# Two norms between an expert layer and the next block: one combined scale, the residual scaled on ScalarE, one weight chunk in two halves of the tokens

### What does this kernel compute?

```python
def rms_norm(x, g):                       # rmsnorm of block 2 is the same
    y = x * lax.rsqrt(jnp.mean(x * x, axis=-1, keepdims=True) + 1e-6)
    return y * g
...
x = x + gt2 * expert_choice_ffn(h, ...)   # end of block 1
x = rms_norm(x, g_final)                  # the residual of block 2
...
h = rmsnorm(x, mix_norm_g[l])             # block 2, l = 0 and 1
u = jnp.einsum("bsd,de->bse", h, w_in)
x = x + mixing_layer(...)
```

### What does the change do?

The gain `gfin_b` is multiplied onto the unscaled tile into `xn`, on VectorE for tiles 0 and 1 and on GpSimd for tiles 2 and 3. ScalarE takes one sum of `x` and one of `xn`; the root of the second with a bias made from the first gives one scale for both norms, and the turns read `xn`. The residual `x` is later written by ScalarE as `xn` times the first norm's reciprocal. TensorE multiplies the early half of the tokens with chunk 1 before it turns to the late half of chunk 0 (layer 0 only). The copies of two constants move behind this work.

```diff
 # GpSimd
                     remainder(m, raw[m % RAW], w_hi, w_lo)
+                    if l + m == 0:
+                        for t in (2, 3):
+                            pool.wait_ge(sem("x_added"), (PAIRS - 1) * 8 + 2 * t + 2)
+                            pool.tensor_tensor(xn[:, t, :], x[:, t, :], gfin_b[:], ALU.mult).then_inc(sem("x_tile"), 1)
 # ScalarE
-            copy(ident_r[:], ident[:])
-            copy(causal_r[:], causal[:]).then_inc(step["mask_parts"], 1)
...
+            def moe_sum(t):
+                act.wait_ge(sem("x_added"), (PAIRS - 1) * 8 + 2 * t + 2)
+                act.drain()
+                act.activation(sq_junk[:], x[:, t, :], ACT.Square, accum_out=ss[:, 4 + t:5 + t])
+                act.drain()
+                act.activation(rms[:, 8 + t:9 + t], ss[:, 4 + t:5 + t], ACT.Identity, scale=EPS / DM, bias=eps_col[:, 2:3])
+            def both_norms(t):
+                act.wait_ge(sem("x_tile"), TT + t + 1)
+                act.activation(sq_junk[:], xn[:, t, :], ACT.Square, accum_out=ss[:, t:t + 1])
+                act.drain()
+                act.activation(rms[:, t:t + 1], ss[:, t:t + 1], ACT.Sqrt, scale=1.0 / DM, bias=rms[:, 8 + t:9 + t])\
+                    .then_inc(sem("rms_ready"), 1)
             split(0)
+            for t in range(2):
+                moe_sum(t)
+                both_norms(t)
+            tile_hi(0, 0)
+            moe_sum(2)
+            both_norms(2)
+            tile_hi(0, 1)
+            split(1)
+            moe_sum(3)
+            both_norms(3)
+            act.activation(rms[:, 4:8], ss[:, 4:8], ACT.Sqrt, scale=1.0 / DM, bias=eps_col[:, 0:1]).then_inc(sem("moe_rms"), 1)
+            tile_hi(0, 2)
+            tile_hi(0, 3)
             for t in range(TT):
-                act.wait_ge(sem("x_added"), (PAIRS - 1) * 8 + 2 * t + 2)
-                act.drain()
-                tile_rms(4 + t, t, "moe_rms")
-                if t:
-                    tile_sum(0, t - 1)
-                if t >= 2:
-                    tile_hi(0, t - 2)
-            tile_sum(0, TT - 1)
-            tile_hi(0, TT - 2)
-            split(1)
-            tile_hi(0, TT - 1)
+                act.activation(x[:, t, :], xn[:, t, :], ACT.Copy, scale=rstd[:, 4 + t:5 + t])
+            copy(ident_r[:], ident[:])
+            copy(causal_r[:], causal[:]).then_inc(step["mask_parts"], 1)
 # TensorE
-            def first_projection(l, b):
-                parts_ready(pe, M_IN, l)
+            def first_projection(l, b, j=0):
+                parts_ready(pe, M_IN + j, l)
                 tiles_ready(l * 2, 2)
-                blocks2(bank[b], M_IN, b, tokens=early)
+                blocks2(bank[2 * j + b], M_IN + j, b, tokens=early)
...  (turn_tile reads (x if n else xn))
                 first_projection(l, 1)
+                if l == 0:
+                    for b in range(2):
+                        first_projection(l, b, 1)
                 tiles_ready(l * 2, TT)
                 for j in range(2):
                     parts_ready(pe, m + j, l)
                     for b in range(2):
-                        blocks2(bank[2 * j + b], m + j, b, before=j > b, tokens=every if j else late)\
+                        blocks2(bank[2 * j + b], m + j, b, before=j > b, tokens=every if j and l else late)\
                             .then_inc(sem("proj_done"), 1)
 # VectorE
-            def moe_scaled(t):
-                dve.wait_ge(sem("moe_rms"), t + 1)
-                dve.reciprocal(rstd[:, 4 + t:5 + t], rms[:, 4 + t:5 + t])
-                dve.drain()
-                stt(x[:, t, :], x[:, t, :], rstd[:, 4 + t:5 + t], gfin_b[:], ALU.mult, ALU.mult)
-                dve.drain().then_inc(sem("x_tile"), 1)
-            for t in range(TT):
+            def last_scattered(t):
                 for piece in (2 * t, 2 * t + 1):
                     add_scattered(PAIRS - 1, piece, bank[piece % 4][:])
-                if t:
-                    moe_scaled(t - 1)
-                if t >= 2:
-                    make_diag(0, t - 2)
-                if t == 3:
-                    take_tile(0, 0)
-                    tile_lo(0, 0)
-            moe_scaled(3)
-            make_diag(0, 2)
+            for t in range(2):
+                last_scattered(t)
+                dve.drain()
+                tt(xn[:, t, :], x[:, t, :], gfin_b[:], ALU.mult).then_inc(sem("x_tile"), 1)
+            make_diag(0, 0)
+            last_scattered(2)
+            take_tile(0, 0)
+            make_diag(0, 1)
+            last_scattered(3)
+            tile_lo(0, 0)
             take_tile(0, 1)
             tile_lo(0, 1)
+            make_diag(0, 2)
+            take_tile(0, 2)
             make_diag(0, 3)
-            for t in (2, 3):
-                take_tile(0, t)
-                tile_lo(0, t)
+            dve.wait_ge(sem("moe_rms"), 1)
+            dve.reciprocal(rstd[:, 4:8], rms[:, 4:8])
+            tile_lo(0, 2)
+            take_tile(0, 3)
+            tile_lo(0, 3)
```

More of the change, by code:

```diff
@@ L115, in build @@
         sin = everything("sin", [P, 8, 32])
-        eps_col = everything("eps_col", [P, 2])
+        eps_col = everything("eps_col", [P, 3])
         ss = everything("ss", [P, 16])
@@ L2063, in turn_tile @@
                 for k in range(KD):
-                    last = mm(bank[b0 + k // 4][:, k % 4 * P:(k % 4 + 1) * P], x[:, t, k * P:(k + 1) * P], diag[:, t, :],
+                    last = mm(bank[b0 + k // 4][:, k % 4 * P:(k % 4 + 1) * P], (x if n else xn)[:, t, k * P:(k + 1) * P], diag[:, t, :],
                               start=True, stop=True)
@@ L2297, in _ @@
             dve.memset(eps_col[:, 1:2], LN_EPS)
+            dve.memset(eps_col[:, 2:3], EPS * EPS)
             dve.drain().then_inc(step["eps_ready"], 1)
```

### What did one profiled run look like?

How to read it: one execution, slowest core, us unless ns; L and a number is a source line. 1 busy time by engine, 2 the same in 40 slices (tenths; PEclk the granted TensorE clock), 3 DMA queues, 4 the chain that set the end, 5 groups by cost and what they waited for, 6 DMA issues and landing times.

```text
span 2705.5 us, 35632 instructions
## 1 busy us (share of the span) xinstructions
PE 2639.9 (98%) x14540; PEld 1979.1 (73%) x14540; DVE 1005.3 (37%) x1837; ACT 832.5 (31%) x1460; POOL 801.9 (30%) x643
## 2 busy tenths in 40 slices
PE   7999999999999999999999899999999999999998
PEld 4777777886558885544453797988888987988887
DVE  3656566623432153222121696300011786200012
ACT  3444444423433241000000427322223336322222
POOL 2222223320114430000000342344455433444453
PEclk9999999999999999999999899999999999999999
DMA  7122222001104229999999321232222221233221
GB/s 276 53 65 71 77 74 62 31 26 61 46 30 141 94 80 372 426 427 426 426 427 425 121 86 47 79 94 94 95 98 88 94 79 48 78 95 106 96 94 47
DMA packets 189046, 382.41 MB, mean 141 GB/s; under 512 B 11889, under 2 KB 146933, under 8 KB 163317
## 3 DMA queue, kind: packets, MB, share of 16 engines
q1 hardware_dynamic: 187712, 379.59, 37.8%
q10 hardware_dynamic: 1205, 0.99, 0.1%
HBM read 378.46 MB, written 2.10 MB: 141 GB/s over the span
## 4 chain that ended last, share of the span: by engine, by line
PE 89%; DVE 4%; ACT 3%; DMA 1%; issue 1%; SPq 1%; DVEq 1%; POOL 0%; ACTq 0%
PE bank L1684 14%; PE bank L1689 14%; PE bank L1688 14%; PE bank L1974 12%; PE bank L1452 5%; PE bank L1921 2%; PE bank L1486 2%; PE bank L1548 2%; PE bank L1557 1%; PE bank L1738 1%; PE bank L1561 1%; PE bank L1467 1%; DMA place<-in_w_down 1%; PE bank L1755 1%; PE bank L1660 1%
## 5 line engine op out<-in xcount | busy, mean ns | idle before, releaser
L755 POOL TENSOR_TENSOR w_lo<-ring,w_hi 128x512 fp32r<-128x512 f32 x384 | 521.6, 1390 | 671.5 <-ACT w_hi L805 671.5
L805 ACT ACTIVATE w_hi<-ring 128x2048 fp32r<-128x2048 f32 x96 | 184.0, 1917 | 622.9 <-PE bank L1684 622.9
L1684 PE MATMUL bank<-hT_hi,w_hi 128*128 128x512 f32 (+1 forms) x928 | 352.7, 380 | 3.4 <-DVE conv_acc L2913 1.6
L1689 PE MATMUL bank<-hT_hi,w_lo 128*128 128x512 f32 (+1 forms) x928 | 347.8, 375 | 0.0
L1688 PE MATMUL bank<-hT_lo,w_hi 128*128 128x512 f32 (+1 forms) x928 | 347.6, 375 | 0.0
L1684 PEld LDWEIGHTS bank<-hT_hi,w_hi 128*128 128x128 f32 x928 | 174.8, 188 | 35.4 <-DVE hT_lo L2815 2.0
L1689 PEld LDWEIGHTS bank<-hT_hi,w_lo 128*128 128x128 f32 x928 | 174.7, 188 | 31.7
L1688 PEld LDWEIGHTS bank<-hT_lo,w_hi 128*128 128x128 f32 x928 | 174.9, 188 | 30.6 <-issue 1.0
L3006 DVE TENSOR_TENSOR ffn_hT<-ffn_sg,bank 128x512 f32<-128x512 f32 x44 | 30.3, 688 | 414.8 <-PE bank L1689 414.8
L755 POOL TENSOR_TENSOR w_lo_m<-ring,w_hi_m 128x512 fp32r<-128x512 f32 x64 | 82.4, 1320 | 302.3 <-ACT w_hi_m L805 302.3
L1452 PE MATMUL bank<-hT,head_w 128*128 128x512 f32 x336 | 156.9, 593 | 0.0
(11 more groups left out here) (525 smaller groups left out, 5239.7 us busy)
## 6 DMA issues: line engine op xcount, KB each, us to landing
ring<-in_w_gate SPq DMA_DIRECT2D x56, 1024.0 KB, 7.7
ring<-in_w_down SPq DMA_DIRECT2D x52, 1024.0 KB, 7.8
ring<-in_w_up SPq DMA_DIRECT2D x46, 1024.0 KB, 8.6
place<-in_w_up SPq DMA_DIRECT2D x40, 1024.0 KB, 18.3
place<-in_w_down SPq DMA_DIRECT2D x34, 1024.0 KB, 24.9
ring<-in_w_in SPq DMA_DIRECT2D x33, 1024.0 KB, 5.2
place<-in_w_gate SPq DMA_DIRECT2D x30, 1024.0 KB, 23.9
head_w<-in_w_in SPq DMA_DIRECT2D x32, 512.0 KB, 4.9
```

The costliest lines, as they stand in the source:

```text
L755: last = pool.tensor_tensor(w_lo[m % 2][:, cs], src[:, cs], w_hi[m % 2][:, cs].bitcast(F32), ALU.subtract)
L805: return act.activation(dst, src, ACT.Copy)
L1684: first = mm(dst, a[0], b[0], start=start, stop=False)
L1689: return mm(dst, a[1], b[0], start=False, stop=stop)
```

### How long did it take before?

| what | value |
|---|---|
| median of three runs | 2708.47 us (2707.21 to 2708.78) |
| span of the profiled execution | 2705.5 us |
| mean granted TensorE clock, share of full speed | 0.996 |
| TensorE matmul busy | 2639.9 us (98%) |
| VectorE, ScalarE, GpSimd busy | 1005.3, 832.5, 801.9 us |
| stretch 1500 to 1505 us | TensorE busy 0.00 us, VectorE 4.80 us, ScalarE 3.88 us |

### Did it help?

Change in run time: +0.19%.

The changed kernel takes 2713.25 us (median of 20 runs, 2711.67 to 2716.97) against 2708.55 us for the kernel before (20 runs, 2706.63 to 2710.96): a ratio of 1.0019, 95% interval 1.0013 to 1.0025. It is slower by 4.7 us.

What follows compares the result with a forecast made beforehand. The prediction took the vector engines to set the time up to the projections, TensorE from there. Its terms, -1 us (earlier projections), +0.4 us (half blocks) and +2 us (wait for chunk 2), gave +1.4 us: 2709.9 us, range 2705.5 to 2714.0.

Steps and rivals of the forecast that it cites:

- The start of the projections: After the last scatter: fourth root at about 1516.5 us instead of 1518.53 us, projections 0 to 2 us earlier, likeliest 1 us.
- The other two terms of the sum: In the projections: 0.4 us more for chunk 1 in half blocks, and about 2 us of TensorE waiting for chunk 2.
- the first, -1 us: The sum's term for the projections after the last scatter: they were to begin 1 us earlier.
- VectorE's four passes saved: After the last scatter: VectorE's four gain-and-scale passes, and ScalarE's wait for each, were to leave the path.
- 0.4 us for eight half blocks: In the first projections: eight half blocks at 2.84 us each last 22.7 us against 22.3 us, 0.4 us more.
- A wait of about 2 us for chunk 2: In the projections: chunk 0's buffer comes back 5.7 us later, so TensorE waits about 2 us for chunk 2.
- The strongest way to end slower: TensorE's turns, further apart, leave the clock low for 48 projection matmuls: about 6 us more, 2716 us; chance of slower 0.09.

### Why was the prediction right, and where it was not?

The forecast was 2709.9 us in a range of 2705.5 to 2714.0 us, no change beyond 0.2%. The measured 2713.25 us (ratio 1.0019) lies inside the range and close to the bound of 0.2% (its interval reaches to 1.0025), but 4.7 us above the kernel before where 1.4 us was forecast. The main cause of the slowdown is that the fourth turn (the multiplication with a diagonal that scales and transposes the fourth tile), and with it the projections, come later instead of earlier: with the second chunk whole again the kernel still took 2711.88 us, 3.3 us above the kernel before. The second cause, 1.4 us, is that the second chunk in halves costs waits. With the third diagonal and the split of chunk 1 also moved in their engines' orders, chunk 1 whole, it took 2708.73 us, the time of before.

**The start of the projections (forecast 1 us earlier).** This is the step that failed. The forecast laid the durations out in the new order, took the fourth tile's root on ScalarE to be the end of the path and put it 2 us earlier. It gave no wait to VectorE's own queue and nothing to what GpSimd does to VectorE. In the changed kernel's trace the projections began 2.4 us later, 29.14 us behind the first matmul of the last scatter instead of 26.72 us. The root came 0.3 us later, and it was not the end of the path: VectorE came to it only 0.76 us after its end, behind the third turn's result.

- On VectorE the third diagonal was made at 1516.81 us though its root was there at 1512.54 us: the remainders of tiles 0 and 1 stood ahead of it. So the third turn came late, and the fourth diagonal stood behind its result. With this order changed alone, and chunk 1 whole, the kernel took 2710.63 us instead of 2711.88 us; the third turn then came early, but the fourth waited for its root behind the split, started behind 6.87 us of idle time at the lower clock, and the projections began no earlier (29.17 us).
- GpSimd made VectorE slower. The first pair of remainders took 3.46 us instead of 1.28 us beside GpSimd's product for tile 3, and the fourth diagonal 1.14 us instead of 0.29 us beside its remainder of chunk 1, 3.0 us together, both on the path. ScalarE, too, waited 2.16 us for tile 1's result behind that pair. Without this wait the fourth root would have ended about 22.4 us behind the scatter (24.60 - 2.16, an estimate), where the forecast had put it (1516.5 - 1494.24 = 22.3 us). With the split moved alone that pair still took 3.45 us and the kernel 2709.55 us, so it is not the whole loss; but no run took GpSimd's product away alone, so its share is argued from these durations and not shown by itself.
- On ScalarE the split of chunk 1, 1.89 us, now stood ahead of the fourth tile's sums. The forecast counted it. It was not on the changed kernel's path, but close behind it. With the split behind the third tile's high part, and chunk 1 whole, the kernel took 2709.55 us instead of 2711.88 us and the projections began at 27.72 us instead of 29.37 us. The root then came 1.8 us earlier, but the fourth diagonal began no earlier (25.57 against 25.59 us); it was shorter, since GpSimd's remainder of chunk 1 had moved behind it with the split, and the turn ran at the higher clock.

That the range held is in part luck. The other two terms of the sum were near, and the wrong sign of the first, -1 us where the traced execution, one of the slower ones, shows 2.4 us later, is about the 3.3 us by which the forecast was too low; the range was wide enough for it, with 0.75 us to spare.

**VectorE's four passes saved.** Only the old passes were gone. For tiles 0 and 1 gain products took their place on VectorE, 1.22 and 2.17 us, and both lie on the path; for tiles 2 and 3 they moved to GpSimd, 2.36 and 2.75 us. No run gained more than 1.1 us at the fourth turn: with both orders mended and chunk 1 whole it started 1.06 us earlier than in the kernel before, and the kernel was still no faster (2708.73 us, ratio 1.0000, 0.9991 to 1.0009). The turn took 3.08 us instead of 2.05 us, at the lower clock for the most part.

**0.4 us for eight half blocks.** About right: 8 x 24 matmuls at 0.12 us are 23.0 us, against 22.5 us before.

**A wait of about 2 us for chunk 2, since chunk 0's buffer comes back after six half blocks.** Right as a mechanism and in size: 1.79 us in the changed kernel's trace. What the forecast missed is a second price behind it. With the half blocks in an order that gives the buffer back early, this wait vanished and the kernel took 2713.68 us all the same, because the first finished block of chunk 1 came 3.2 us later, and with it the convolution and rotation on VectorE, for which TensorE then waited 1.4 us. Measured by itself, on the kernel with both orders mended, the halves cost 2.3 to 2.7 us (2711.46 against 2708.73 us, and 0.5 us less when each is taken against the kernel before beside it); in the changed kernel they cost 1.4 us (2713.25 against 2711.88 us). Why less there, the runs do not settle; the intervals, about 0.09% to either side, allow one value for both.

**The strongest way to end slower, a low clock in the first 48 projection matmuls, 6 us.** It came in part. The changed kernel's first projections ran at the lower clock for 2.3 us, a loss of 1.0 us. At the spacings measured, 0.21 us against 0.12 us, 48 matmuls would have lost 4.3 us and not 6 us. Behind the wait for chunk 2 its profiled execution lost another 1.6 us in the same way. That execution was the longest of 20 runs, 3.7 us over the median, so its 7.5 us are not the median run's 4.7 us.

What stays open: how the median run's 4.7 us divide between the late start, the waits and the clock, since only one execution of the changed kernel was traced, and how much of the late start is VectorE's order and how much GpSimd's work beside it.

### What carries over to other kernels?

When work is taken off one engine, write down the new order of every engine around it and ask for each wait what stands ahead of it in that engine's own queue: here two pairs of remainders, not needed yet, stood ahead of the diagonal that TensorE was waiting for, and a weight split stood ahead of the next root. Ask as well what the work that is moved to another engine does to the durations beside it: here a product moved to GpSimd lay beside a pair of VectorE's instructions that took 3.46 us instead of 1.28 us. Splitting a block so that its first half can start early delays the block's end, and everything that hangs on a finished block or on a returned buffer moves with it; here nothing was there to be filled by the early half. And compare the profiled execution's own time with the median before its losses are added up.

### What did the runs show of the hardware?

VectorE and GpSimd held each other up. Two VectorE subtractions of 128x512 with both inputs in SBUF took 3.46 us when GpSimd's product of 128x1024 began 0.16 us behind the first of them, and 1.28 us when that product was over; the product itself took 2.75 us instead of 2.36 us. The pair ended at 1513.88 us, 0.55 us behind the product's end at 1513.33 us, which is about the time of one of the two subtractions. The Trainium skill, page "SBUF — State Buffer", section "Who interferes with whom", says that a VectorE instruction with two SBUF inputs contends with a GpSimd instruction that reads SBUF, and that the port pair they share is an exclusive lock; the trace agrees, with the second subtraction ending 0.55 us behind the product.

The same wait had two outcomes for the clock. Behind a wait of 1.79 us the changed kernel's next seventeen matmuls lasted 3.61 us, about 0.21 us apart, at the lower level of 1.2 GHz; behind the same wait in the kernel with the halves, the diagonal and the split moved they stood 0.12 us apart from the second on, at 2.4 GHz. A microsecond behind the wait in the changed kernel, and in the second fence in the other (busy us and count of each engine, then the granted clock, the DMA share and GB/s):

```profile
1552.00:1553.00 1.00, 1.00 (x6) 1.00 (x6) 0.93 (x2) 1.00 (x1) 0.00 (x0) 0.50 0.47 89
```

```profile
1547.00:1548.00 1.00, 1.00 (x11) 1.00 (x10) 0.85 (x3) 0.89 (x1) 0.00 (x0) 1.00 0.34 57
```

So in these two traces the length of the wait alone does not tell which clock follows it.
